# A half slot for the scales: squares, reciprocal root and broadcast of a block moved ahead, scans set round the emptying of x, one POOL subtraction in eight pieces

## The chip, the cores and the metric

One Trainium2 chip, all eight NeuronCores, one program on each. The metric is the device time in microseconds of the slowest core. The profile is one execution on the chip, and its views are those of the slowest of its cores, core 1. Engines are named as in the profile: PE is TensorE's matmuls, PEld its weight loads, DVE VectorE, ACT ScalarE, POOL GpSimd, SP SyncE, which issues the DMAs here.

## The reference, cut to what matters

One layer over 4096 positions of width 1024. After an RMS norm one projection gives two groups of channels: a convolution module, and an RWKV-7 time mixing with 8 heads of 64. What the change touches is the norm's scale for the projection and the recurrence:

```python
def rmsnorm(x, g):
    y = x * lax.rsqrt(jnp.mean(x * x, axis=-1, keepdims=True) + RMS_EPS)
    return y * g

def token_shift(p, mu):
    prev = jnp.pad(p, ((0, 0), (1, 0), (0, 0)))[:, :-1]
    return p + (prev - p) * mu

p = rmsnorm(x, pre_g) @ w_in
# r, k, v, z_r and the two low-rank inputs come from token_shift(p)
w_log = -jax.nn.softplus(-(w0 + jnp.tanh(wd) @ w_up)) - 0.5
decay = jnp.exp(-jnp.exp(w_log))
# the recurrence, one step per position and head:
sa = einsum('bhvk,bhk->bhv', state, -kk_t)
state = state * w_t + sa * (kk_t * a_t) + v_t * k_t
y = einsum('bhvk,bhk->bhv', state, r_t)
```

The output is the normed mixture through an output projection, normed again and added to x.

## The kernel before, in words

**Split over cores.** Each core owns 512 positions. `own_phase` computes what needs these alone (convolution, r, z). `state_phase` runs the recurrence over all 4096 positions that the core has to see, so each core repeats it. `y_phase` forms the outputs of the own positions, and `out_phase` the closing projection. The change lies in `state_phase` alone.

**Tiles, blocks and slots.** The state phase works on 32 tiles of 128 positions (two chunks of 64), and projects in 16 blocks of 256 positions, two tiles each. Its loop runs over slots `s` from -4 to 32. In slot `s` three tiles are in work: `e = s + 1` (its decays and keys are formed), `i = s` (the triangular inverse is built, levels 2, 4, 8, 16 and then 32), and `c = s - 1` (the state passes through it, one chunk after the other: y0, x0, s0, then y1, x1, s1). A block's nine projection units (24 matmuls of 128 x 256 each, operands split in a high and a low part) are spread over two slots: five in a slot with even `s`, four in one with odd `s`, cut into twelve portions (`fill(0)` to `fill(11)`) that stand between PE's other steps. The other engines have `hook(0)` to `hook(11)` at the same points, where they take a finished unit: DVE multiplies it by the scales (L1150), ACT forms the two shares of the token shift (`keep_unit`, L871 and L872), POOL adds them (`mix_unit`, L1032 to L1034).

**The order of the work** is written out by hand, engine by engine, and held together by semaphores. Each engine runs its own queue strictly in order. PSUM has six banks that all steps share in a ring: `slot_steps` lists the steps of a slot in order, and step n may be filled when step n - 6 has been drained. So the place of a step in that list says whose bank it takes. Of a slot's steps this matters below: bkT0, bkT1, x00, x01, kk, q2, s0, u2, y1 follow each other, so s0 takes the bank of bkT0 (drained by ACT, L926).

**The path of a block's x.** SP loads the transposed x of a block into `xt` (L796). ACT copies it to `xhi` at hook 4 of an even slot (L967), POOL subtracts that from `xt` into `xlo` in one instruction of 128 x 2048 elements (`low`, L1038). Then SP loads the same positions again, rows as they are, into the same room (L800). ACT squares them with a sum, in two halves (`square`, L864), in the following odd slot, at hooks 3 and 5. DVE turns the sums into a reciprocal root (`scales`, `rsqrt_steps`) in twelve small steps, one for each `tick()`: L1157, L152, L155, and three times L159, L162, L165. The ticks begin behind `turn(4)`; what is left, the two diagonal tiles (L1162), comes at the slot's end. PE multiplies these by ones to spread the scales over the partitions (step rs, L1560), last of all in the odd slot; ACT copies them to `rsb` (L1000), and DVE uses them for the block's units from the next slot on.

**The first half of a slot on DVE**, which the change also touches: the triangular matrix of tile i from step L (L1185 to L1191), A times k (L1202), the four scans over the decay logs (L1209, one for each pair of heads), the emptying of x (`take_x(0)`, L1216), rho (L1241, L1243), a unit's scaling (L1150), the emptying of q2 (`level_q(2)`, L1249), and the first state update (`take_state(0)`: L1227, then two halves L1232). PE's product for the state (s0, `form_state(0)`, line L1371 with B_K) waits for the emptied x; its next product for y (y1, `form_y(1)`, L1371 with A_Ak) waits for the state update. Lines L1387 and L1402 are PE's level products q and u (64 matmuls of 32 x 32 each), L1257 the emptying of u.

**POOL in a slot**: k0 (L1057), the decay logs (L1061), then km and the product of a and k (L1065 and L1067, as soon as ACT's L910 is done), the mask (L1083), the first state copy (`keep_state(0)`, L1077), two products for BK (L1099, L1100) behind hook 5, `low` in even slots, the second state copy.

## Time and profile before

| | us |
|---|---|
| median of three runs | 1636.8 (1625.04 to 1637.04) |
| the profiled execution, device time | 1631.5 |
| its span, first to last instruction, core 1 | 1629.7 |
| spans of the eight cores | 1601.9 to 1629.7 |
| mean granted clock of PE, eight cores (core 1: 0.849) | 0.849 to 0.877 |

Device time of the profiled execution is 1.8 us more than its span, and lies 5.3 us under the median of the runs. Durations below come from that execution. Start times in a timeline are us from the span's start; in brackets stands how long the engine had been idle and whose work ended the wait. "x4" in a row of a timeline is four instructions that follow each other. A row for a line gives shortest, median and longest duration in ns. The granted clock is PE's: 1.00 is 2.4 GHz throughout, and the level below it is half of that. In a window's row the columns are busy us and the number of instructions of PE, PEld, DVE, ACT and POOL, then the clock, the DMA engines' busy share and GB/s.

### The profile page before, as it was taken

What the parts mean: (1) busy time and instruction counts of PE and PEld (TensorE: products, weight loads), DVE (VectorE), ACT (ScalarE), POOL (GpSimd) and SP (SyncE); (2) the same over time, 40 slices, a digit from 0 to 9 for tenths busy, and PEclk for the clock granted to TensorE, in tenths of its full rate; (3) what the DMA queues carried; (4) which work ended last, traced back from release to release, by engine and by line L of the source; (5) the groups of instructions that cost most, each with busy time, mean ns of one, the idle gap of its engine ahead of it and who ended that gap; (6) DMA issues with size and microseconds to landing.
All of it is one profiled execution on the core that took longest, in us unless ns stands there. A gap on an engine that the chain in (4) does not pass through costs nothing. (4 is left out here: it accounts for less than half of the span.)

```text
span 1629.7 us, 69069 instructions; the slowest of 8 cores (1601.9 to 1629.7 us)
## 1 busy us (share of the span) xinstructions
PE 1352.0 (83%) x31034; PEld 1217.5 (75%) x31034; DVE 957.3 (59%) x1981; ACT 752.7 (46%) x1718; POOL 610.2 (37%) x801
## 2 busy tenths in 40 slices
PE   4787655999898989888998999889998999865958
PEld 3677545888788878778888888788888888754736
DVE  1799934455556656556555666556656655543172
ACT  3232234655455645445554555445556654411151
POOL 1465603544343535434343435344443533301040
PEclk8888766889798989989897999789999988755669
DMA  7311414110000001010000000000100111218311
GB/s 142 104 53 46 149 46 135 43 55 30 29 29 30 29 29 32 27 54 30 29 29 29 29 29 30 29 29 29 55 30 29 43 35 46 87 39 261 132 65 52
DMA packets 59814, 90.71 MB, mean 56 GB/s; under 512 B 34144, under 2 KB 37216, under 8 KB 57472
## 3 DMA queue, kind: packets, MB, share of 16 engines
q1 hardware_dynamic: 59520, 86.28, 17.2%
q8 instruction: 246, 4.03, 1.0%
q14 instruction: 48, 0.39, 0.1%
HBM read 72.62 MB, written 13.65 MB: 53 GB/s over the span
## 5 line engine op out<-in xcount | busy, mean ns | idle before, releaser
L1351 PE MATMUL b_pj<-b_x_hi,b_w_hi 128*128 128x256 f32 x1152 | 353.8, 307 | 35.0 <-DVE b_w_lo L1124 34.0
L1351 PE MATMUL b_pj<-b_x_lo,b_w_hi 128*128 128x256 f32 x1152 | 352.3, 306 | 0.0
L1351 PE MATMUL b_pj<-b_x_hi,b_w_lo 128*128 128x256 f32 x1152 | 351.9, 305 | 0.0
L1351 PEld LDWEIGHTS b_pj<-b_x_hi,b_w_hi 128*128 128x128 f32 x1152 | 234.0, 203 | 42.7 <-issue 26.5
L1351 PEld LDWEIGHTS b_pj<-b_x_lo,b_w_hi 128*128 128x128 f32 x1152 | 233.9, 203 | 5.0
L1351 PEld LDWEIGHTS b_pj<-b_x_hi,b_w_lo 128*128 128x128 f32 x1152 | 232.9, 202 | 5.3
L871 ACT ACTIVATE b_keep<-b_raw,b_mu 128x256 f32<-128x256 f32 x144 | 73.2, 508 | 302.2 <-DVE b_raw L1150 301.0
L1032 POOL COPY b_carry<-b_raw 128x1 f32<-128x1 f32 x144 | 29.9, 208 | 390.2 <-ACT b_raw L872 389.9
L593 PE MATMUL a_pj<-a_x_hi,a_w_hi 128*128 128x272 f32 x320 | 103.9, 325 | 48.1 <-DVE a_raw L547 28.1
L1150 DVE TENSOR_TENSOR b_raw<-b_pj,b_rs 128x256 f32<-128x256 f32 x144 | 60.1, 418 | 123.0 <-PE b_pj L1351 120.9
L1387 PE MATMUL b_bank<-b_U,b_L_T 32*32 32x16 f32 x8192 | 100.5, 184 | 31.9 <-DVE b_U L1257 21.5
L1387 PEld LDWEIGHTS b_bank<-b_U,b_L_T 32*32 32x32 f32 x8192 | 86.9, 111 | 51.9 <-DVE b_U L1257 27.1
L593 PEld LDWEIGHTS a_pj<-a_x_hi,a_w_hi 128*128 128x128 f32 x320 | 70.3, 220 | 51.5 <-issue 51.5
L1209 DVE TENSOR_TENSOR_SCAN b_log_W<-shape_consts_state,b_log_W 128x128 f32<-128x128 f32 x128 | 103.8, 870 | 4.7 <-POOL b_log_W L1061 3.7
L593 PE MATMUL a_pj<-a_x_hi,a_w_lo 128*128 128x272 f32 x320 | 101.3, 316 | 0.0
L593 PE MATMUL a_pj<-a_x_lo,a_w_hi 128*128 128x272 f32 x320 | 101.2, 316 | 0.0
L1232 DVE TENSOR_TENSOR b_X_V<-b_S_sum,b_W_end 64x256 f32<-64x256 f32 x126 | 92.6, 735 | 3.0
L1257 DVE TENSOR_TENSOR b_U<-b_U,b_bank 128x128 f32<-128x128 f32 x128 | 36.5, 285 | 95.5 <-PE b_bank L1402 95.3
L1033 POOL TENSOR_TENSOR b_mix<-b_raw,b_keep 128x255 f32<-128x255 f32 x144 | 91.5, 635 | 0.0
L1249 DVE TENSOR_TENSOR b_Q<-b_bank,shape_consts_state 128x128 f32<-128x128 f32 x128 | 36.7, 287 | 87.6 <-PE b_bank L1387 85.6
L1065 POOL TENSOR_TENSOR b_k_mod<-b_k_mod,b_mix 128x512 f32<-128x512 f32 x32 | 42.7, 1334 | 118.1 <-ACT b_k_mod L910 118.1
L1402 PE MATMUL b_bank<-b_Q,b_U_T 32*32 32x16 f32 x6144 | 78.7, 185 | 9.2 <-issue 8.8
(213 smaller groups left out, 3214.8 us busy)
## 6 DMA issues: line engine op xcount, KB each, us to landing
b_xT<-in_xT_seen SPq DMA_DIRECT2D x16, 1024.0 KB, 5.1
b_xT<-in_x_seen SPq DMA_DIRECT2D x16, 1024.0 KB, 5.1
a_w<-in_w_units SPq DMA_DIRECT2D x20, 512.0 KB, 3.6
out_w<-in_w_out SPq DMA_DIRECT2D x8, 512.0 KB, 14.8
b_mix<-in_w_prefix SPq DMA_DIRECT2D x5, 576.0 KB, 10.1
a_xT<-in_xT_own SPq DMA_DIRECT2D x4, 544.0 KB, 9.7
a_x<-in_x_own SPq DMA_DIRECT2D x1, 2048.0 KB, 15.0
own_mix<-a_mix SPq DMA_DIRECT2D x8, 256.0 KB, 2.6
```

The source lines that it names most:

```text
L593: last = pe.matmul(pj[b][h][:], w[:, st, kb], x[:, kb, hs], start=kb == 0 and n == 0, stop=kb == KB - 1 and n == 2)
L871: act.activation(keep[:, g % 2], raw[:, g % 2], ACT.Copy, scale=mq[:, o:o + 1])
L1033: pool.tensor_tensor(out[:, 1:], past[:, b, 0:RB - 1], keep[:, b, 1:], ADD)
L1065: pool.tensor_tensor(km[:], km[:], mixed_units(U_K, e, NP), MUL).then_inc(km_ready, 1)
L1150: v.tensor_tensor(raw[:, g % 2], pj[g % 2][:], rsb[:, m % 2], MUL).then_inc(raw_ready, 1)
L1209: last = v.tensor_tensor_scan(cum[:, p], cst("run"), cum[:, p], 0.0, MUL, ADD)
L1232: last = v.tensor_tensor(every_second(nxt, par), T[half(par)], bc(WE[half(par), c % 3, :, ck], HD), MUL)
L1249: ring.drained(v.tensor_tensor(Q[:], ring.blocks((f"q{b}", s), QB // 2), over(cst(f"level{b}"), NH), MUL), (f"q{b}", s))
L1257: ring.drained(v.tensor_tensor(cols, cols, u, ADD), (f"u{b}", s))
L1351: last = pe.matmul(pj[g % 2][:], w[:, kb, cs], x[:, m % 2, kb], start=kb == 0 and n == 0, stop=kb == KB - 1 and n == 2)
L1387: last = pe.matmul(out[rows, j], LD[rows, j], cols[rows, j], start=True, stop=True)
L1402: last = pe.matmul(out[rows, j], ut[rows, j], Q[rows, j], start=True, stop=True)
```

## The change

The squares of a block are taken at the end of the even slot (`squares`, behind hook 11) instead of at hooks 3 and 5 of the odd one; those of block 0 ahead of the loop. DVE's ticks begin behind the last scan and end ahead of `level_u(8)`, where the diagonals are now made. Step rs stands behind vT in the list of steps and in PE's order, and ACT's copy of it behind that of vT. DVE empties x (`take_x(0)`) behind the first scan; the other three follow. POOL waits for the scans (`cum_ready`) before L1065 and L1067. `low` becomes eight subtractions of 128 x 256 elements, of which the last raises the semaphore.

```diff
--- before.py
+++ after.py
@@ -640,8 +640,8 @@
     steps = [("lora_w", e), ("lora_a", e), ("L", i), ("ak0", i), ("ak1", i), ("y0", c), ("bkT0", i), ("bkT1", i),
              ("x00", c), ("x01", c), ("kk", e),
              ("q2", i), ("s0", c), ("u2", i), ("y1", c), ("q4", i), ("x10", c), ("x11", c), ("u4", i), ("q8", i),
-             ("s1", c and s < tiles), ("u8", i), ("q16", i), ("vT", i), ("u16", i), ("q32", i), ("d32", i),
-             ("rs", s % 2 and 0 <= (s + 3) // 2 < tiles // 2)]
+             ("s1", c and s < tiles), ("u8", i), ("q16", i), ("vT", i), ("rs", s % 2 and 0 <= (s + 3) // 2 < tiles // 2),
+             ("u16", i), ("q32", i), ("d32", i)]
     return [name for name, there in steps if there]
 
 
@@ -854,14 +854,14 @@
         def _(act):
             ch = Chain(act, ech)
             act.wait_ge(g_loaded, 16)
-            def square(m, j):
-
-                if j == 0:
-                    act.wait_ge(n_loaded, 16 * (m + 1))
-                    if m >= 1:
-
-                        act.wait_ge(rs_ready, 2 * m)
-                act.activation(xn[:, j], xn[:, j], ACT.Square, accum_out=ss[:, 0, j:j + 1]).then_inc(ss_ready, 1)
+            def squares(m):
+
+                act.wait_ge(n_loaded, 16 * (m + 1))
+                if m >= 1:
+
+                    act.wait_ge(rs_ready, 2 * m)
+                for j in range(2):
+                    act.activation(xn[:, j], xn[:, j], ACT.Square, accum_out=ss[:, 0, j:j + 1]).then_inc(ss_ready, 1)
 
             def keep_unit(m, o):
                 g = m * NU + o
@@ -954,9 +954,6 @@
                 if has_c:
                     ring.wait_filled(act, ("y1", s))
                     ring.drained(act.activation(Y[:, 1], ring.whole(("y1", s)), ACT.Copy), ("y1", s))
-                squared = s % 2 and 0 <= (s + 3) // 2 < blocks
-                if squared:
-                    square((s + 3) // 2, 0)
                 hook(4)
                 m = (s + 4) // 2
                 if s % 2 == 0 and 0 <= m < blocks:
@@ -966,8 +963,6 @@
                         act.wait_ge(pj_filled, (m - 1) * NU)
                     act.activation(xhi[:, m % 2], xt[:], ACT.Copy).then_inc(hi_ready, 1)
                 hook(5)
-                if squared:
-                    square((s + 3) // 2, 1)
                 hook(6)
                 hook(7)
                 hook(8)
@@ -978,6 +973,9 @@
                         other = mine(1 - ck)
                         last = act.activation(XV[other, i % 2, ck], ring.heads(("vT", s))[other], ACT.Copy)
                     ring.drained(last, ("vT", s))
+                if ("rs", s) in ring.at:
+                    ring.wait_filled(act, ("rs", s))
+                    ring.drained(act.activation(rsb[:, (s + 3) // 2 % 2], ring[("rs", s)][:, 0:RB], ACT.Copy), ("rs", s))
                 hook(9)
                 if 0 <= s + 2 < tiles:
                     lora_tanh(s + 2)
@@ -994,10 +992,8 @@
                         last = act.activation(QO[quad(par, 1)], ring.blocks(("q32", s), QB)[quad(par, 1)], ACT.Copy)
                     ring.drained(last, ("q32", s))
                 hook(11)
-                if ("rs", s) in ring.at:
-                    m = (s + 3) // 2
-                    ring.wait_filled(act, ("rs", s))
-                    ring.drained(act.activation(rsb[:, m % 2], ring[("rs", s)][:, 0:RB], ACT.Copy), ("rs", s))
+                if s % 2 == 0 and s > first_slot and 0 <= m < blocks:
+                    squares(m)
 
             slot(first_slot)
             for kb in range(KB):
@@ -1005,6 +1001,7 @@
                 act.activation(whi[:, kb], wst[kb], ACT.Copy, scale=gcol[:, kb:kb + 1]).then_inc(whi_ready, 1)
             act.wait_ge(c_loaded, 16 * n_consts)
             act.wait_ge(setup, 2)
+            squares(0)
             for s in slots[1:]:
                 slot(s)
 
@@ -1035,7 +1032,9 @@
 
             def low(m):
                 pool.wait_ge(hi_ready, m + 1)
-                pool.tensor_tensor(xlo[:, m % 2], xt[:], xhi[:, m % 2].bitcast(F32), SUB).then_inc(lo_ready, 1)
+                for kb in range(KB):
+                    last = pool.tensor_tensor(xlo[:, m % 2, kb], xt[:, kb], xhi[:, m % 2, kb].bitcast(F32), SUB)
+                last.then_inc(lo_ready, 1)
 
             def slot(s):
                 e, i, c = s + 1, s, s - 1
@@ -1061,6 +1060,7 @@
                     pool.tensor_scalar(cum[:], cum[:], -KAPPA / 2, -KAPPA / 2, MUL, ADD).then_inc(aff_ready, 1)
                 hook(0)
                 if has_e:
+                    pool.wait_ge(cum_ready, e + 1)
                     pool.wait_ge(t1_ready, e + 1)
                     pool.tensor_tensor(km[:], km[:], mixed_units(U_K, e, NP), MUL).then_inc(km_ready, 1)
                     pool.wait_ge(k0_ready, e + 1)
@@ -1203,11 +1203,14 @@
                                                    over(cst("before")[half(ck)], NP), MUL)
                         ring.drained(last, (f"ak{par}", s))
                 hook(0)
-                if has_e:
-                    v.wait_ge(aff_ready, e + 1)
-                    for p in range(NP):
+                def scan(p):
+
+                    if has_e:
+                        if p == 0:
+                            v.wait_ge(aff_ready, e + 1)
                         last = v.tensor_tensor_scan(cum[:, p], cst("run"), cum[:, p], 0.0, MUL, ADD)
-                    last.then_inc(cum_ready, 1)
+                        if p == NP - 1:
+                            last.then_inc(cum_ready, 1)
 
                 def take_x(ck):
 
@@ -1232,9 +1235,13 @@
                         last = v.tensor_tensor(every_second(nxt, par), T[half(par)], bc(WE[half(par), c % 3, :, ck], HD), MUL)
                     last.then_inc(S_ready, 1)
 
+                scan(0)
                 hook(1)
                 if has_c:
                     take_x(0)
+                for p in range(1, NP):
+                    scan(p)
+                tick()
                 if has_e:
                     ring.wait_filled(v, ("kk", s))
                     r3 = rho[:, e % 3]
@@ -1242,6 +1249,7 @@
                     ring.wait_drained(v, ("kk", s))
                     v.reciprocal(r3, r3).then_inc(rho_ready, 1)
                 hook(2)
+                tick()
 
                 def level_q(b):
                     if level_runs(s):
@@ -1288,15 +1296,23 @@
                 level_q(2)
                 if has_c:
                     take_state(0)
+                tick()
                 hook(3)
+                tick()
                 level_u(2)
+                tick()
                 hook(4)
                 turn(2)
+                tick()
                 level_q(4)
+                tick()
                 if has_c:
                     take_x(1)
+                tick()
                 hook(5)
+                tick()
                 level_u(4)
+                tick()
                 hook(6)
                 turn(4)
                 tick()
@@ -1304,30 +1320,20 @@
                 tick()
                 if has_c:
                     take_state(1)
-                tick()
                 hook(7)
-                tick()
+                for _ in steps:
+                    pass
                 level_u(8)
-                tick()
                 hook(8)
                 turn(8)
-                tick()
                 level_q(16)
-                tick()
                 form_A()
-                tick()
                 hook(9)
                 level_u(16)
-                tick()
                 turn(16)
-                tick()
                 hook(10)
-                tick()
-                tick()
                 hook(11)
                 level_d()
-                for _ in steps:
-                    pass
 
             for s in slots:
                 slot(s)
@@ -1546,12 +1552,6 @@
                     for p in range(NP):
                         last = pe.transpose(ring.pairs(("vT", s))[:, p], vv[:, p], cst("ident"))
                     ring.filled(last, ("vT", s))
-                fill(9)
-                level_u(16)
-                fill(10)
-                off_q()
-                fill(11)
-                off_d()
                 if ("rs", s) in ring.at:
                     m = (s + 3) // 2
                     pe.wait_ge(rs_ready, 2 * m + 2)
@@ -1559,6 +1559,12 @@
                     for j in range(2):
                         last = pe.matmul(ring[("rs", s)][:, j * P:(j + 1) * P], cst("ones"), diag[:, j], start=True, stop=True)
                     ring.filled(last, ("rs", s))
+                fill(9)
+                level_u(16)
+                fill(10)
+                off_q()
+                fill(11)
+                off_d()
 
 
             early = projections(first_slot + 2)
```

## Rows read from the trace of the kernel before

**Rows 1.** Busy us, share, instructions by engine; page, part 1
```profile
PE 1352.0 (83%) x31034; PEld 1217.5 (75%) x31034; DVE 957.3 (59%) x1981; ACT 752.7 (46%) x1718; POOL 610.2 (37%) x801
```

**Rows 2.** Who waited for whom: us in total, times, longest
```profile
PE b_bank L1371 <- DVE b_X_V L1216: 37.2, 30, 2.2
...
PE b_bank L1560 <- DVE b_diag L1162: 29.4, 15, 2.9
...
PE b_bank L1387 <- DVE b_U L1257: 21.5, 27, 1.1
```

**Rows 3.** Timeline of PE, two slots: start, us, work, [idle before]
```profile
717.30 0.69 PE L1371 MATMUL b_bank<-b_X_V,b_B_K 128*64 128x64 f32 x16 [1.62 <-DVE b_X_V L1216]
...
733.74 0.73 PE L1387 MATMUL b_bank<-b_U,b_L_T 32*32 32x16 f32 x64 [1.05 <-DVE b_U L1257]
...
742.14 0.93 PE L1560 MATMUL b_bank<-b_diag,shape_consts_state 128*128 128x128 f32 x4 [1.95 <-DVE b_diag L1162]
...
751.13 0.68 PE L1449 MATMUL b_bank<-b_Y,b_inverse_T 64*64 64x64 f32 x16
...
755.32 0.69 PE L1371 MATMUL b_bank<-b_X_V,b_B_K 128*64 128x64 f32 x16 [0.90 <-DVE b_X_V L1216]
...
757.96 0.69 PE L1371 MATMUL b_bank<-b_X_V,b_A_Ak 128*64 128x64 f32 x16
...
770.63 0.73 PE L1387 MATMUL b_bank<-b_U,b_L_T 32*32 32x16 f32 x64 [1.11 <-DVE b_U L1257]
```

**Rows 4.** Windows: stretch, busy and count by engine, PE's clock, DMA
```profile
1220.50:1254.50 34.00, 29.54 (x920) 26.51 (x914) 23.97 (x61) 20.14 (x50) 14.32 (x25) 1.00 0.11 35
...
852.70:891.00 38.30, 33.98 (x917) 30.57 (x914) 23.92 (x61) 20.11 (x50) 14.46 (x25) 0.84 0.09 31
...
304.00:1397.00 1093.00, 992.46 (x27561) 900.31 (x27560) 658.51 (x1549) 586.94 (x1432) 454.61 (x686) 0.91 0.10 34
```

**Rows 5.** Timeline of DVE, odd slot, its second half
```profile
729.15 1.18 DVE L1157 TENSOR_SCALAR b_ss<-b_ss 128x2 f32<-128x2 f32 x1 [1.00 <-ACT b_xT L864]
...
741.12 0.97 DVE L1162 TENSOR_SCALAR b_diag<-shape_consts_state,b_ss 128x128 f32<-128x128 f32 x2
```

**Rows 6.** Line L152: ns min/median/max, first and last start
```profile
L152 DVE TENSOR_SCALAR b_ss<-b_ss x16: 169/1120/1210, 269.6 to 1314.3; 128x2 int32<-128x2 int32 x16
```

**Rows 7.** Timeline of ACT, odd slot
```profile
707.40 1.14 ACT L894 ACTIVATE b_log_W<-b_bank,b_vec 128x128 f32<-128x128 f32 x4 [0.34 <-PE b_bank L1473]
...
714.41 1.05 ACT L926 ACTIVATE b_B_K<-b_bank 128x512 f32<-128x512 f32 x2
...
721.81 1.05 ACT L864 ACTIVATE b_xT<-b_xT 128x1024 f32<-128x1024 f32 x1
```

**Rows 8.** DMAs of line L800, from issue to landing
```profile
DMA to landing us min/median/max: 4.8/5.1/6.7
```

**Rows 9.** Timeline of DVE, odd slot, its first half
```profile
713.14 3.26 DVE L1209 TENSOR_TENSOR_SCAN b_log_W<-shape_consts_state,b_log_W 128x128 f32<-128x128 f32 x4
...
718.50 1.18 DVE L1232 TENSOR_TENSOR b_X_V<-b_S_sum,b_W_end 64x256 f32<-64x256 f32 x2
```

**Rows 10.** Line L1209: ns min/median/max
```profile
L1209 DVE TENSOR_TENSOR_SCAN b_log_W<-shape_consts_state,b_log_W x128: 390/425/1520, 288.4 to 1406.8; 128x128 f32<-128x128 f32 x128
```

**Rows 11.** Timeline of POOL, odd slot
```profile
712.87 1.26 POOL L1065 TENSOR_TENSOR b_k_mod<-b_k_mod,b_mix 128x512 f32<-128x512 f32 x1 [3.07 <-ACT b_k_mod L910]
...
714.09 1.40 POOL L1067 TENSOR_TENSOR b_tanh_a<-b_tanh_a,b_k 128x512 f32<-128x512 f32 x1
```

**Rows 12.** Line L1232: ns min/median/max
```profile
L1232 DVE TENSOR_TENSOR b_X_V<-b_S_sum,b_W_end x126: 417/422/2923, 346.1 to 1460.5; 64x256 f32<-64x256 f32 x126
```

**Rows 13.** Timeline of POOL, even slot
```profile
764.65 4.56 POOL L1038 TENSOR_TENSOR b_x_lo<-b_xT,b_x_hi 128x2048 fp32r<-128x2048 f32 x1
```

**Rows 14.** Timeline of DVE, even slot
```profile
766.60 3.33 DVE L1232 TENSOR_TENSOR b_X_V<-b_S_sum,b_W_end 64x256 f32<-64x256 f32 x2
```

**Rows 15.** Line L1077: ns min/median/max
```profile
L1077 POOL TENSOR_TENSOR b_S<-b_S_sum,b_W_end x63: 611/615/912, 348.2 to 1461.0; 128x256 f32<-128x256 f32 x63
```

## The prediction, made before the changed kernel ran

> **What bounds the kernel now.** I read the busy table of the page first: PE is busy 1352 us of a span of 1629.7, DVE 957, ACT 753 and POOL 610 [rows 1]. So PE is the engine to look at, and the question is where it stands still. The chain that ended last reaches back over the closing projection alone, so it says nothing of the slot loop; the table of waits does. In that loop PE stands still for three reasons: 29.4 us for the scales at the end of odd slots, 37.2 us for the emptying of x ahead of the state product, 21.5 us for the emptying of a level product [rows 2]. Together 88 us, some 5.4% of the span. I then took two neighbouring slots of core 1, the slowest, and laid the engines beside each other: an odd one (706.2 to 743.0) and an even one (743.0 to 777.8). There the waits are 1.62 (state product), 1.05 (level 16) and 1.95 us (scales) in the odd slot, 0.90 and 1.11 us in the even one [rows 3]. They come back with nearly these sizes in every pair, 15 pairs in all.
>
> The second thing to see is PE's clock. The loop from 304 to 1397 us ran at a mean granted clock of 0.91 [rows 4], a mix of the two levels, 2.4 and 1.2 GHz. Two odd slots with the same work took 34.00 us at 1.00 and 38.30 at 0.84 [rows 4]. In 38.30 us at 0.84 the low level held 38.3 x 0.16 x 2 = 12.3 us and cost 4.3: 0.35 us lost for each us at the low level. Over the loop that is 1093 x 0.09 x 2 = 197 us low, and 69 us lost.
>
> **The scales (rs).** In odd slots DVE makes the reciprocal root in twelve small steps spread over the slot's second half, then two diagonal tiles at its very end (741.12, 0.97 us) [rows 5], and PE, which has finished its last level at 740.2 (742.14 less its wait), waits 1.95 us for them [rows 3]. The squares come half a slot earlier in the new order, the steps start behind the scans, the diagonals stand behind the second state update, and PE's product with them behind the transposes of v, some 2 us after the diagonals can be ready. PE's four matmuls remain; the wait goes, in 15 slots: 29 us. What could be late next is DVE's start into the following slot, but it waits for PE there. Bounds: 25 to 29.
>
> What the move costs: the two diagonals (1 us) now stand ahead of the emptying of level 8, which already ends late in this slot. But two of the steps that stood there, 1.18 and 1.12 us long (the second by its median) for two columns [rows 5, 6], leave with them; alone such a step needs 0.17. They sat out POOL's two products for BK. In their place come a last small step and the state update, which will sit out the same two products. So I leave the 1.05 us of the odd slot as it is. Bounds: 0.4 us better or worse, 6 us over 15 slots.
>
> The squares are two activations, 1.05 us and a short read of the sum each [rows 7], 2.3 us together. Before they stood where ACT was idle. Now they stand at the end of the even slot, behind the mixing of its last unit, so ahead of the next slot's tanh L894, for which ACT was free only 0.34 us early [rows 7]. All that ACT does in the first half of the odd slot moves by 2.0 us. Queued there are the tanhs, y, k squared, km, the copy of A and the emptying of bkT0 and bkT1 (L926, first half done at 714.95). The state product s0 takes the bank that bkT0 had (six steps ahead in the ring), so in the odd slot it can't start before 714.95 + 2.0 = 716.95, where it now starts at 717.30 [rows 3]. The x of the block lands 4.8 to 6.7 us after its issue [rows 8], behind POOL's subtraction, which ends some 8 us before the squares want it; that is hidden, with 1 to 3 us to spare.
>
> **Scans round the emptying of x.** The four scans take 3.26 us (713.14) [rows 9]. Yet the shortest scan is 0.39 us, the longest 1.52 [rows 10], and POOL's L1065 and L1067 (1.26 and 1.40 us) begin within the same stretch [rows 11]: two of the four scans each sit out one of them. Alone, four scans take some 1.3 us. The change lets POOL's two products wait for the scans, so 1.9 us leave DVE's path in each slot, and puts the emptying of x (two operations, 0.8 us: from the scans' end at 716.40 to PE's start of s0 at 717.30, less a tenth) behind the first scan instead of behind the fourth. In the odd slot x is then empty at 714.3 and PE could start s0 at 715.7; as shown, ACT holds it until 716.95. In the even slot the 0.90 us go.
>
> Waits move, though, not only vanish. Behind s0 come ten projection matmuls, u2 and y1, and y1 needs the state update (L1232), the last of DVE's chain: even slot, 755.32 to 757.96 [rows 3]. Without the wait PE is at y1 at 757.06. DVE gets x at 751.8, when its product is done (751.13 and 0.68) [rows 3], empties it until 752.6 and is through the other three scans at 753.8; s0, now from 754.4 to 755.1, then sets the sum (L1227, some 0.4 us) and the update's start, 755.6. But POOL's two products now start with the end of the scans, 753.8, and hold until 756.5. The update's two halves, 0.42 us each when alone [rows 12], stood beside POOL's L1083 before (1.18 us instead of 0.84) [rows 9]; now the first sits out L1067, the second L1083, and y1 can start at 757.6. Of 0.90 us 0.4 is left. In the odd slot s0 at 716.95 gives y1 0.35 us earlier, with the state update ready by then. Sum: 15 x (0.35 + 0.4) = 11 us. Bounds: all 37 us if the update meets no product of POOL; 22 us lost if both its halves sit out a full one (1.4 us each, y1 0.75 us later than now in 30 slots).
>
> The Trainium skill bears on this, in SBUF — State Buffer, section Who interferes with whom: a DVE instruction with two inputs in SBUF contends with a GpSimd instruction that reads SBUF, and whoever starts first keeps the ports for its whole instruction. By that rule the scans are freed, and the added wait moves the same block onto the state update, which has two such inputs too; the trace agrees, since both scans and L1232 are stretched to the end of POOL's instruction. That the update then decides is a rival below.
>
> **POOL's subtraction in eight pieces.** L1038 runs 4.56 us in one go [rows 13], and DVE's update at 766.60 takes 3.33 us instead of 0.85 [rows 14], to just behind its end; so level 8 is emptied late and PE waits 1.11 us at 770.63 [rows 3]. A piece has 128 x 256 elements, as L1077 has, 0.61 us [rows 15]: eight take 4.6 to 5.0 us. In between DVE gets its turn, as scans do between L1065 and L1067. The two halves then wait at most 0.6 us each: 2.0 us, 1.3 less, more than the wait. 11 us over the even slots (half of the 21.5 [rows 2]). Bounds: 0 if POOL's pieces never let DVE in, 12. POOL's 0.4 us more are hidden: POOL is busy 610 us of the span [rows 1], and next in its queue is the mixing of a unit that PE has yet to finish.
>
> **Slots behind the last block.** Two slots without projections hang on the same DVE chain: 1 to 2 us each, 3 together. Bounds 0 to 5.
>
> **The clock.** The idle time of PE goes from 88 to about 37 us. That it falls with idle time I can't read from these rows: the slot at 1.00 had the same kind of waits. I take a third of the 69 us, 23. Bounds: 0 and 60; nothing suggests that less idle time costs clock, but the eight cores, with the same work, have mean clocks from 0.849 to 0.877, and 0.02 is 15 us either way.
>
> **Sum.** 29 + 0 + 11 + 11 + 3 + 23 = 77 us. The profiled execution took 1631.5 us, so 1554.5; the median of the runs is 1636.8, 5.3 above it: 1560 us.
>
> **Rivals.**
> - The clock gives nothing back and the odd slot stays bound by ACT: 1636.8 - 54 = 1583. For it: the waits at s0 and level 16 remain in odd slots (1.3 and 1.05 us), and the clock falls with those too. Against: the wait at the end is the longest. Chance 0.22.
> - The clock comes back nearly whole (60 us instead of 23), the rest as summed: 1523. For it: one slot with all its waits ran at 1.00. Chance 0.13.
> - The two products of POOL hold up the state update in full in both slots (the rule above): 11 us gained become 22 lost, 1593. For it: L1232 is already stretched by the shorter L1083. Against: DVE reaches it when the first product is over. Chance 0.10.
> - POOL's pieces follow each other so closely that DVE waits for all eight: 11 us stay, 1571. Against: the scans slip in between two products. Chance 0.08.
> - The change doesn't do what it says, since the squares come so late that the steps end behind the old place: only pieces and scans count, 1610. Chance 0.03.
> - Slower: ACT decides. The squares wait for x; each us that x lands behind the squares' turn moves ACT's whole chain and with it y, s0 and the scans of the odd slot. From 7 to 8 us of landing on it costs PE one for one; from some 12 us on (5 us lost in each of 15 pairs, 75 us) the gain is eaten up, and at 14 us the kernel takes 1660. The longest landing here is 6.7 [rows 8]. Chance 0.03.
> - My forecast: 0.41.
>
> About 1% (16 us) can be told from no change. Faster by more than that are all but the slower one and some part of the one before it: 0.93; within 1%: 0.05; slower: 0.02. The range: 1530 leaves out most of the case of 1523, 1600 takes in those of 1571, 1583 and 1593; outside are 0.2.
>
> **What would show it.** Right: no wait of PE at the product of the scales (L1560's); scans of 0.4 us throughout, some 50 us busy together (128 of 0.4); a new wait of PE at y1 in even slots, with the state update stretched to the end of L1067; in odd slots a wait of 1.2 to 1.4 us at s0, now put down to ACT's emptying of bkT0; L1232 never over 1.1 us beside the eight pieces; 1.05 us at level 16 in odd slots only; the loop's clock at 0.93 to 0.95. Wrong: y1 waits of over 1.5 us, tanhs of ACT that wait for x's landing, or a clock that stays at 0.91.

## The result, and the profile after

The changed kernel takes 1499.99 us in the median of four runs (1491.14 to 1503.44), against 1634.17 for the kernel before beside it: 0.918 of its time, with a 95% interval of 0.912 to 0.924. The forecast was 1560 with a range of 1530 to 1600, so the sign was right and the size was not: the kernel is 60 us faster than forecast, and 30 us below the low end of the range. The profiled execution took 1491.14 us, 140 less than the one before, where the sum said 77; by the medians it is 134. A die of the chip is at times in a slower state with a lower clock: the medians here are of all runs, the ratios of those outside that state.

In the new kernel L1377, L1393 and L1408 are PE's products that were L1371, L1387 and L1402; the scans are L1211, the emptying of x L1219, the state update L1235, the emptying of u L1265 and the pieces L1036. The busy row of the page, to be laid beside [rows 1]; it is that of core 0, now the slowest core:

```profile
PE 1264.3 (85%) x31034; PEld 1141.0 (77%) x31034; DVE 892.0 (60%) x1981; ACT 748.2 (50%) x1718; POOL 633.6 (43%) x913
```

PE has as many matmuls as before and is busy for 88 us less (94 on core 1). No instruction of PE was taken out; a busy time that falls with the same work is PE's clock. Half of the gain and more stands in this one row. The window of the loop says it directly, core 1, columns as in [rows 4] (there the loop had 0.91):

```profile
304.00:1270.00 966.00, 924.90 (x28154) 839.27 (x28151) 603.47 (x1584) 594.59 (x1463) 480.46 (x796) 0.99 0.12 39
```

What PE still waited for on core 1, to be laid beside [rows 2]:

```profile
PE b_bank L1377 <- DVE b_X_V L1235: 10.1, 18, 1.4
PE b_bank L1377 <- ACT b_B_K L926: 8.8, 13, 0.7
...
PE b_bank L1522 <- ACT b_W_inv L905: 7.0, 1, 7.0
PE b_bank L1393 <- DVE b_U L1265: 6.7, 14, 0.8
...
PE b_bank L1560 <- DVE b_diag L1162: 0.2, 1, 0.2
```

The scales' product (L1560) waited 29.4 us and now 0.2. The 37.2 us at s0 have become 8.8 us behind ACT, in odd slots, and 10.1 us at y1 behind the state update. The level products fell from 21.5 to 6.7. One new wait stands in the first slot: 7.0 us for ACT, whose squares of block 0 now stand ahead of the loop. Two slots of PE's timeline, an odd one (713.4 to 744.1) and an even one (744.1 to 776.1), the counterpart of [rows 3]:

```profile
723.91 0.69 PE L1377 MATMUL b_bank<-b_X_V,b_B_K 128*64 128x64 f32 x16 [0.70 <-ACT b_B_K L926]
...
737.31 0.73 PE L1393 MATMUL b_bank<-b_U,b_L_T 32*32 32x16 f32 x64 [0.54 <-DVE b_U L1265]
...
738.46 0.61 PE L1560 MATMUL b_bank<-b_diag,shape_consts_state 128*128 128x128 f32 x4
...
754.14 0.69 PE L1377 MATMUL b_bank<-b_X_V,b_B_K 128*64 128x64 f32 x16
...
757.22 0.69 PE L1377 MATMUL b_bank<-b_X_V,b_A_Ak 128*64 128x64 f32 x16 [0.35 <-DVE b_X_V L1235]
```

Where there were 1.62, 1.05 and 1.95 us in the odd slot there are 0.70, 0.54 and nothing; in the even one 0.90 and 1.11 have become 0.35 at y1. DVE in the odd slot, the diagonals, and then DVE and POOL in the even one, in order of time:

```profile
736.22 0.84 DVE L1162 TENSOR_SCALAR b_diag<-shape_consts_state,b_ss 128x128 f32<-128x128 f32 x2
```
```profile
754.83 1.30 POOL L1067 TENSOR_TENSOR b_tanh_a<-b_tanh_a,b_k 128x512 f32<-128x512 f32 x1
...
755.33 1.83 DVE L1235 TENSOR_TENSOR b_X_V<-b_S_sum,b_W_end 64x256 f32<-64x256 f32 x2
...
756.08 0.80 POOL L1083 TENSOR_TENSOR b_L_mask<-shape_consts_state,b_rho_heads 128x256 f32<-128x256 f32 x1
...
763.88 5.96 POOL L1036 TENSOR_TENSOR b_x_lo<-b_xT,b_x_hi 128x256 fp32r<-128x256 f32 x8
...
765.97 1.88 DVE L1235 TENSOR_TENSOR b_X_V<-b_S_sum,b_W_end 64x256 f32<-64x256 f32 x2
```

Read the first update (755.33): two halves in 1.83 us, where two alone take 0.84 [rows 12]. By the single records the first half ends 0.28 us behind L1067 and the second 0.28 us behind L1083: each sits out one product, as the forecast had it. The second update (765.97) stands inside the eight pieces and takes 1.88 us, where it took 3.33 beside the one long subtraction [rows 14]. The eight pieces take 5.96 us instead of 4.56 [rows 13]: a piece takes 0.74 us in the median, and the two that DVE's halves meet take 0.92 and 0.94. By line over the whole kernel:

```profile
L1036 POOL TENSOR_TENSOR b_x_lo<-b_xT,b_x_hi 128x256 fp32r<-128x256 f32 x128 | 100.9, 826 | 2.3 <-ACT b_x_hi L964 2.3
...
L1211 DVE TENSOR_TENSOR_SCAN b_log_W<-shape_consts_state,b_log_W 128x128 f32<-128x128 f32 x128 | 47.2, 412 | 9.5 <-POOL b_log_W L1060 7.6
```

The scans take 47.2 us together (columns: busy, mean ns | idle before), 412 ns each, where one took 870 on the mean before.

The account of the loop was made over all eight cores from the trace's records, from the start of the second slot's lora product to that of the thirty-first, the mean of the cores:

| us | before | after | less |
|---|---|---|---|
| length of this stretch | 1049.6 | 917.2 | 132.4 |
| PE's idle time put down to another engine | 80.4 | 21.1 | 59.3 |
| PE's idle time put down to issue | 19.7 | 13.3 | 6.4 |
| the rest, by difference: the same work at another clock | 949.5 | 882.8 | 66.7 |
| time below the full clock | 163.9 | 4.0 | 159.9 |

66.7 us for 159.9 us is 0.42 us for each us below the full clock; the forecast had 0.35. Outside this stretch the first slot costs 3.4 us more and the end 4 less.

### The profile page after: what moved, and what is told of

Read it like the earlier page. It is cut to its first block and busy times, and to the rows that moved or that the text cites. A ratio compares the mean times of both kernels' runs of the same rounds, so it can differ in the third digit from the quotient of the medians.

```text
span 1489.4 us, 69213 instructions; the slowest of 8 cores (1473.0 to 1489.4 us)
## 1 busy us (share of the span) xinstructions
PE 1264.3 (85%) x31034; PEld 1141.0 (77%) x31034; DVE 892.0 (60%) x1981; ACT 748.2 (50%) x1718; POOL 633.6 (43%) x913
## 5 line engine op out<-in xcount | busy, mean ns | idle before, releaser
L1357 PE MATMUL b_pj<-b_x_hi,b_w_hi 128*128 128x256 f32 x1152 | 340.1, 295 | 38.9 <-POOL b_x_lo L1036 33.1
L1357 PE MATMUL b_pj<-b_x_lo,b_w_hi 128*128 128x256 f32 x1152 | 340.1, 295 | 0.3 <-issue 0.3
L1357 PE MATMUL b_pj<-b_x_hi,b_w_lo 128*128 128x256 f32 x1152 | 339.7, 295 | 0.0
L1357 PEld LDWEIGHTS b_pj<-b_x_hi,b_w_hi 128*128 128x128 f32 x1152 | 221.6, 192 | 44.6 <-POOL b_x_lo L1036 33.3
L1357 PEld LDWEIGHTS b_pj<-b_x_hi,b_w_lo 128*128 128x128 f32 x1152 | 221.6, 192 | 5.1 <-issue 0.4
L1357 PEld LDWEIGHTS b_pj<-b_x_lo,b_w_hi 128*128 128x128 f32 x1152 | 221.6, 192 | 4.7
L1029 POOL COPY b_carry<-b_raw 128x1 f32<-128x1 f32 x144 | 35.3, 245 | 289.0 <-ACT b_raw L872 288.6
L1065 POOL TENSOR_TENSOR b_k_mod<-b_k_mod,b_mix 128x512 f32<-128x512 f32 x32 | 40.8, 1274 | 172.6 <-DVE b_log_W L1211 169.4
L1393 PEld LDWEIGHTS b_bank<-b_U,b_L_T 32*32 32x32 f32 x8192 | 83.3, 107 | 27.8 <-DVE b_U L1265 10.4
L1393 PE MATMUL b_bank<-b_U,b_L_T 32*32 32x16 f32 x8192 | 96.5, 182 | 9.5 <-DVE b_U L1265 7.0
L1036 POOL TENSOR_TENSOR b_x_lo<-b_xT,b_x_hi 128x256 fp32r<-128x256 f32 x128 | 100.9, 826 | 2.3 <-ACT b_x_hi L964 2.3
L1235 DVE TENSOR_TENSOR b_X_V<-b_S_sum,b_W_end 64x256 f32<-64x256 f32 x126 | 90.4, 717 | 3.0
L456 POOL TENSOR_TENSOR a_w_lo<-a_w,a_w_hi 128x1024 fp32r<-128x1024 f32 x20 | 52.4, 2624 | 90.7 <-ACT a_w_hi L374 90.7
L1408 PE MATMUL b_bank<-b_Q,b_U_T 32*32 32x16 f32 x6144 | 76.1, 182 | 9.3 <-issue 9.0
## 6 DMA issues: line engine op xcount, KB each, us to landing
a_xT<-in_xT_own SPq DMA_DIRECT2D x4, 544.0 KB, 10.1
```

What stands on the lines that cost most here:

```text
L456: pool.tensor_tensor(wlo[:, st], wst[:, st], whi[:, st].bitcast(F32), SUB).then_inc(wlo_ready, 1)
L1036: last = pool.tensor_tensor(xlo[:, m % 2, kb], xt[:, kb], xhi[:, m % 2, kb].bitcast(F32), SUB)
L1065: pool.tensor_tensor(km[:], km[:], mixed_units(U_K, e, NP), MUL).then_inc(km_ready, 1)
L1235: last = v.tensor_tensor(every_second(nxt, par), T[half(par)], bc(WE[half(par), c % 3, :, ck], HD), MUL)
L1357: last = pe.matmul(pj[g % 2][:], w[:, kb, cs], x[:, m % 2, kb], start=kb == 0 and n == 0, stop=kb == KB - 1 and n == 2)
L1393: last = pe.matmul(out[rows, j], LD[rows, j], cols[rows, j], start=True, stop=True)
```

## The experiments

Sixteen kernels ran, on three chips, each beside runs of the kernel before. The first question was the clock, since that term was the one far off.

### Does the idle time bring the clock down?

**d_all**: the kernel before, in which PE fills its long waits with matmuls of no use, of 256 columns each, and does so ahead of the wait: 14 ahead of the scales' product, 6 or 12 ahead of s0, 8 ahead of level 16. No engine gets done earlier; only PE isn't idle.

```diff
# cut: the conditions, the place ahead of level 16 and the moved wait for the bank are left out
+    dummies(("rs", s), 14)
     pe.wait_ge(rs_ready, 2 * m + 2)
...
+    dummies((f"s{ck}", s), (6, 12)[s % 2])
     for par in range(2):
         ring.wait_drained(pe, (f"x{ck}{par}", s))
```

> The kernel before, with PE's three waits filled by work whose result nobody reads (matmuls 128x256 on constant weights into the bank of the step that follows: 14 ahead of rs, 6 or 12 ahead of s0, 8 ahead of level 16). No wait of the chain is shortened. Theory A (PE's clock falls because PE stands idle, and most of what the change gave beyond its waits is the clock): granted clock in the loop 0.97 or more where it was 0.91, time 1565 to 1595. Rival (the clock has another cause, and filled waits change nothing): clock 0.90 to 0.93, time 1630 to 1650.

Measured: 1587.55 us, ratio 0.974 (0.970 to 0.978). The kernel does more work than before, waits for the same things, and is some 43 us faster. So idle time of PE costs clock here; this is shown, not argued. The same window of core 6, before and in d_all:

```profile
304.00:1270.00 966.00, 873.94 (x24275) 793.34 (x24279) 586.18 (x1383) 525.42 (x1280) 406.66 (x608) 0.91 0.09 32
```
```profile
304.00:1270.00 966.00, 944.68 (x26471) 860.72 (x26471) 625.96 (x1461) 553.50 (x1348) 433.30 (x644) 0.99 0.10 34
```

The low level holds 22 us of the loop in the mean of the cores, where it held 163. The gain isn't all of the 67 us: in the loop 124 of the 164 us below the full clock are still there, but some 100 of them at 0.81 and not at half; the last section shows this level.

**d_rs**: only the scales' wait filled, 14 matmuls. It is the longest wait of all, and the obvious suspect.

> The kernel before with only the wait at rs filled (14 matmuls of 128x256 that nobody reads, ahead of PE's wait). Nothing in the chain gets shorter. A1: the low level falls from some 160 to 60 to 90 us, 1634 - 30 to 45: 1590 to 1605. A2: 130 us or more stay low, 1618 to 1630.

Measured: 1628.23 us in ten runs, ratio 0.996 (0.993 to 0.999), a gain of 6 us, though the longest idle time of all was gone. That is in the range of A2; the low level holds 127 us of the loop in place of 163. What PE waited for at s0 on core 1 is 40.1 us in place of 37.2:

```profile
PE b_bank L1371 <- DVE b_X_V L1216: 40.1, 29, 2.0
```

**d_s0**: the other half of d_all: the waits at s0 and level 16 filled, that of the scales left open (`dummies` at those two places only).

> The kernel before with the waits at s0 and level 16 filled (6 or 12, and 8 matmuls), the one at rs left idle; the counterpart of the kernel with rs alone filled, which gained 7 us. Theory A3 (each wait of 1.6 us and more brings the clock down by itself, so filling one of two leaves the other): low level in the loop some 70 to 90 us where it was 146, 1600 to 1612. Rival A4 (the waits at s0 are the ones that count, rs hardly does): low under 40 us, 1585 to 1597.

Measured: 1605.27 us, ratio 0.984 (0.981 to 0.987). That is 0.6 of d_all's gain, with fifteen waits of 1.95 us still there. The time is in the range of A3, while the low level holds 51 us of the loop, 47 of them between 300 and 1200 us: fewer than A3 had and more than A4. Together the two say that no single wait of a slot is the cause: each long one brings the clock down by itself. Their effects nearly add up, 36 us of low level less in d_rs and 112 in d_s0 against 141 in d_all.

**t5 and t9**: a dose. They start from the changed kernel without its scales part (u_rs below), in which the scales' wait of 1.95 us is the one long wait that is left, and shorten it with 5 or 9 useless matmuls:

```diff
+    ring.before_fill(pe, ("rs", s))
+    dummies(("rs", s), 5)
     pe.wait_ge(rs_ready, 2 * m + 2)
-    ring.before_fill(pe, ("rs", s))
```

> The changed kernel without its scales part (1569.6 us, low clock 76 us in the loop, one wait of 1.95 us in each odd slot), 5 of TensorE's products of 256 columns with no use put into that wait, so that 1.4 us of it are left. Theory 'a wait of 1.6 us or more brings the clock down, a shorter one doesn't': nearly all of the low clock is gone, 1540 to 1550 us. Rival 'the low time goes with the sum of idle time': a quarter of the way, 1560 to 1567 us. Rival 'the waits only shift': no change, 1567 to 1573.

> The same with 9 such products, about 1.0 us of the wait left. Theory of one long wait: as with 5, 1540 to 1550 us. Rival of the sum: half of the way, 1553 to 1560 us. Rival of shifted waits: no change.

Measured: 1559.43 us with 5, ratio 0.950 (0.944 to 0.956), and 1552.37 with 9, 0.949 (0.943 to 0.955), against 1569.61, 0.960 (0.956 to 0.964) for u_rs. The waits at the scales on core 1, u_rs, t5 and t9 in turn:

```profile
PE b_bank L1569 <- DVE b_diag L1165: 30.3, 15, 3.1
```
```profile
PE b_bank L1574 <- DVE b_diag L1165: 18.6, 15, 3.5
```
```profile
PE b_bank L1574 <- DVE b_diag L1165: 10.8, 15, 2.0
```

Fifteen waits have shrunk from 1.95 us in the median to 1.16 and 0.58, more than the 1.4 and 1.0 us that the expectations had planned for. Between 300 and 1200 us the low level held, as the mean of the eight cores, 71 us in u_rs, 48 in t5, 29 in t9 and 4 in the changed kernel. The theory that waits from 1.6 us on do all the harm wanted 1540 to 1550 from t5 already; it falls. The times lie just under the two ranges of the rival of the sum. The loss goes down with the waits step by step, but a dose changes their length and their sum together. Other kernels show that the sum alone doesn't set it: between 300 and 1200 us the waits over 0.3 us add up to 71 us in d_rs and 70 in u_rs, and the low level holds 110 and 71. In time t5 and t9 can't be told apart; in the clock they can.

How a fall looks in u_rs on core 1: 1.95 us of idle time end at 719.50, and the window from 720.90 on has half the clock, while the one with most of the wait in it still had all of it.

```profile
719.50 0.71 PE L1569 MATMUL b_bank<-b_diag,shape_consts_state 128*128 128x128 f32 x4 [1.95 <-DVE b_diag L1165]
```
```profile
716.50:719.30 2.80, 1.06 (x36) 0.81 (x34) 2.07 (x5) 1.01 (x3) 0.90 (x4) 1.00 0.00 0
720.90:724.20 3.30, 3.30 (x100) 2.90 (x101) 0.51 (x2) 2.17 (x8) 0.62 (x1) 0.50 0.02 5
```

I counted in the trace's records, on all cores, after how many waits of PE a fall of the clock to the low level began within a few us. Two waits close together can both be credited with one fall, and the counts move with how near a fall has to be (for the long waits before, between 0.63 and 0.81 of them), so it is a table of tendencies:

| wait of PE, us | before | u_rs | t5 | t9 | after |
|---|---|---|---|---|---|
| 1.6 and more | 150 of 219 | 80 of 114 | 9 of 20 | 12 of 20 | 0 of 4 |
| 1.2 to 1.6 | 13 of 27 | 19 of 38 | 12 of 19 | 11 of 27 | 1 of 6 |
| 0.8 to 1.2 | 26 of 199 | 29 of 149 | 44 of 293 | 14 of 161 | 3 of 38 |
| 0.3 to 0.8 | 12 of 154 | 11 of 288 | 9 of 228 | 17 of 411 | 5 of 393 |

This also explains the row that had misled me. A slot of the kernel before, with all its waits, had run at 1.00 [rows 4]; a good part of the long waits, a fifth at least, pass without a fall, so such slots must turn up, and one of them is no evidence that waits are harmless.

### What is each part worth?

Three kernels are the changed one with one part undone, three are the kernel before with that part alone.

```diff
# u_piece: the changed kernel, the subtraction in one instruction again (s_piece: the reverse, on the kernel before)
-                for kb in range(KB):
-                    last = pool.tensor_tensor(xlo[:, m % 2, kb], xt[:, kb], xhi[:, m % 2, kb].bitcast(F32), SUB)
-                last.then_inc(lo_ready, 1)
+                pool.tensor_tensor(xlo[:, m % 2], xt[:], xhi[:, m % 2].bitcast(F32), SUB).then_inc(lo_ready, 1)
# u_scans: the scans in one run ahead of take_x(0), POOL's new wait gone (s_scans: the reverse)
-                scan(0)
+                for p in range(NP):
+                    scan(p)
                 hook(1)
...
-                for p in range(1, NP):
-                    scan(p)
...
-                    pool.wait_ge(cum_ready, e + 1)
```

u_rs takes back everything else of the diff: the squares at hooks 3 and 5, the old ticks, rs as the last step (s_rs: the reverse).

> The changed kernel without its scales part (squares, steps, diagonals and rs at their old places). Both theories: the wait of 1.95 us at rs is back in 15 odd slots, 29 us. Theory A: the clock falls behind these waits too, 0.94 to 0.97, and costs 15 to 30 us more: 1540 to 1560. Rival (each wait costs only itself): 1525 to 1535 at a clock of 0.99.

> The changed kernel with its scans in one run ahead of the emptying of x and without POOL's wait for them. Both: scans of 1.4 us beside POOL's products are back, and the waits at s0 (1.6 and 0.9 to 1.0 us), 20 to 25 us. Theory A: clock 0.94 to 0.97, 10 to 30 us more: 1530 to 1555. Rival: 1520 to 1526 at 0.99.

> The changed kernel with POOL's subtraction in one piece. Both: the state update of 3.3 us and the wait of 1.1 us at level 16 are back in even slots, 17 us: 1515 to 1520. Theory A: a wait of 1.1 us seldom lowers the clock (0.97 to 0.99), 0 to 10 us more, up to 1528. Rival: 1515 to 1518.

> The kernel before with the scales part alone (squares, steps, diagonals and rs ahead); scans and POOL's subtraction as before. Theory A1 (the wait at rs is what brings the clock down, the shorter ones seldom do): 29 us of waits and 40 to 50 us of clock go, 1555 to 1568. Rival A2 (every wait of 1 to 1.6 us brings it down too): the low level still holds 100 us or more of the loop, 1572 to 1590. Rival of additive parts: what the part was worth on top of the others (70 us), 1565.

> The kernel before with the scans part alone (scans round the emptying of x, POOL's two products behind them). Waits fall by some 20 us. A1: the wait at rs keeps the clock low (some 120 to 140 us at the low level), so 1634 - 20 - 10 to 20: 1594 to 1606. A2: with the waits at s0 gone half of the low stretches go, 1575 to 1590.

> The kernel before with POOL's subtraction in eight pieces alone. Waits fall by 10 to 12 us. A1: clock nearly as before, 1617 to 1624. A2: 1605 to 1615.

| part | taken back from the changed kernel | put alone into the kernel before |
|---|---|---|
| scales | 1569.61, ratio 0.960 (0.956 to 0.964) | 1539.87, 0.943 (0.938 to 0.948) |
| scans | 1526.38, 0.934 (0.928 to 0.939) | 1584.95, 0.971 (0.967 to 0.975) |
| pieces | 1515.63, 0.928 (0.925 to 0.931) | 1615.31, 0.987 (0.983 to 0.992) |

u_rs came out slower than both of its expectations and s_rs faster than all three; u_scans lies at the end of the range in which each wait costs only itself, u_piece in both of its ranges, s_scans in that of A2 and s_piece at its end.

In ratios to the kernel before the three parts are worth 0.042, 0.016 and 0.010 from above and 0.057, 0.029 and 0.013 from below; the whole is 0.082. From below they add up to more than the whole, from above to less: each part gets rid of waits whose cost in clock the others then can't win again, and what is left after two parts costs little clock. Put in alone all three give more than the waits that the forecast had for them: 93 us for 29, 47 for 11, 20 for 11. In the scales part the clock is the larger half (between 300 and 1200 us the low level held 146 us before and holds 23 in s_rs, 52 us at the price above), and there was a second thing in it. PE's waits in s_rs, core 1:

```profile
PE b_bank L1373 <- DVE b_X_V L1216: 19.2, 17, 2.2
...
PE b_bank L1389 <- DVE b_U L1261: 13.7, 19, 1.2
...
PE b_bank L1373 <- ACT b_B_K L926: 9.1, 13, 0.7
```

The odd slots' 1.62 us at s0 are 0.7 here too, with the scans unmoved. The squares push all of ACT's first half of an odd slot 2 us back, in the changed kernel as in this one; ACT in the odd slot of the former:

```profile
714.20 1.04 ACT L864 ACTIVATE b_xT<-b_xT 128x1024 f32<-128x1024 f32 x1
...
716.40 1.14 ACT L894 ACTIVATE b_log_W<-b_bank,b_vec 128x128 f32<-128x128 f32 x4
```

L910 then ends later, POOL's L1065 and L1067, which wait for it, start behind the scans, and DVE has its path free in the odd slots without any new wait. The forecast had seen ACT's delay as a cost alone.

### What in the scans part does the work?

**s_wait**: the kernel before and one line, POOL's wait; the scans stay in one run.

```diff
+                    pool.wait_ge(cum_ready, e + 1)
                     pool.wait_ge(t1_ready, e + 1)
```

> The kernel before with one line more: POOL waits for the scans ahead of L1065 and L1067. The scans stay in one run ahead of the emptying of x. Theory W (what the scans part gives comes from keeping POOL's products off the scans): scans of 0.4 us, no wait at s0 over 0.5 us, the rs wait of 1.95 us stays: about what the whole scans part gave, 1578 to 1592. Rival I (it comes from emptying x behind the first scan): 1605 to 1630.

Measured: 1573.99 us, ratio 0.967 (0.962 to 0.971), as good as the whole scans part alone. A line that only makes an engine wait takes 55 us off. The scans in that kernel, and in u_wait (below) without the wait (ns, shortest/median/longest):

```profile
L1210 DVE TENSOR_TENSOR_SCAN b_log_W<-shape_consts_state,b_log_W x128: 394/399/427, 288.1 to 1345.3; 128x128 f32<-128x128 f32 x128
```
```profile
L1210 DVE TENSOR_TENSOR_SCAN b_log_W<-shape_consts_state,b_log_W x128: 391/425/1542, 289.2 to 1267.5; 128x128 f32<-128x128 f32 x128
```

Free of POOL no scan takes over 0.43 us; beside POOL's products the longest takes 1.54.

**u_inter**: the changed kernel with its wait, the four scans in one run ahead of the emptying of x.

> The changed kernel with its four scans in one run ahead of the emptying of x; POOL still waits for them. Theory W: x would be empty by 9.1 us of the slot, PE wants it at 9.8: 1497 to 1506, no difference. Rival I: waits at s0 are back, 1512 to 1525.

Measured: 1494.83 us, ratio 0.916 (0.912 to 0.919), the same as the changed kernel. While POOL waits, emptying x three scans earlier, 1.2 us, is worth nothing.

**u_wait**: the changed kernel without the wait.

> The changed kernel without the one added wait of POOL (for the scans' end), the scans still standing round the emptying of x. Theory W (the wait does the work of the scans part): 1520 to 1530 us, as the kernel without the whole scans part (1526). Rival (with the squares half a slot ahead, POOL is late by itself and the wait is passed at once): 1495 to 1505 us.

Measured: 1509.65 us, ratio 0.922 (0.917 to 0.927): between the two expectations, 10 us above the median of the changed kernel, with intervals that overlap. The scans tell more than the time. Of a slot's four, 1.8 in an odd and 1.0 in an even slot take over 0.7 us here (mean of the cores); in u_scans, with neither the wait nor the new order, it is 0.3 and 2.0. So the scans that now stand behind the emptying of x meet POOL's products again in the odd slots too. It costs less than in u_scans, since x is emptied ahead of them: PE's 17.5 us at s0 behind DVE (mean of the cores in the loop) are gone. Without wait and without the new order it was 1526, with either of them 1495 and 1510.

### What is late next?

**b_act**: in the changed kernel ACT empties bkT0 and bkT1 ahead of its copy of A, so that s0 in the odd slot need not wait for it.

> The changed kernel with ACT's emptying of bkT0 and bkT1 ahead of its copy of A, so that s0's bank is free 1.7 us sooner; the wait of 0.70 us at s0 in odd slots should go. If PE takes it all: 0.7 x 15 = 10 us, 1487 to 1492. If the state update, held to the end of L1067, is what then decides (y1 wanted at 12.2 us of the slot, ready at 12.7): 2 to 4 us, 1495 to 1499.

Measured: 1496.01 us, ratio 0.915 (0.912 to 0.919), which can't be told from the changed kernel. PE on core 1:

```profile
PE b_bank L1377 <- DVE b_X_V L1235: 15.4, 29, 1.4
...
PE b_bank L1393 <- DVE b_U L1265: 8.5, 17, 0.7
```

ACT's 8.8 us are gone, and 5 of them are back one step later, at y1.

**b_all**: b_act, and in addition POOL's two products wait for the first state update, and three of DVE's ticks move to behind `turn(4)`.

```diff
+                    if has_c:
+                        pool.wait_ge(S_ready, 2 * c + 1)
```

> The changed kernel, with ScalarE emptying bkT0 and bkT1 ahead of its copy of A, two of VectorE's ticks of the state moved behind the turns, and POOL waiting for the first half of the state update ahead of its product with the run's scale. If the waits of y1 that are left (0.35 us in an even slot, 5.5 to 11 us in a whole run) stand on the state update beside POOL's product, they go and the time is 1483 to 1491 us against 1496 for the kernel with ScalarE's order alone; if POOL's later product makes the decays late for the scaled keys, those products of TensorE wait instead and it is 1500 or more.

Measured: 1543.02 us, ratio 0.939 (0.934 to 0.945), some 40 us worse than b_act by the ratios and 47 by the medians. That is a miss on the bad side, and not at the products that the expectation feared for. The waits at y1 went from 15.4 to 2.3 us, as meant, but:

```profile
PE b_bank L1394 <- DVE b_U L1267: 29.7, 24, 3.1
```

The level product waits up to 3.1 us for DVE, where the longest was 0.7, and the loop's clock on core 1 is back at 0.96. What held DVE, in an even slot of core 1:

```profile
387.46 5.55 POOL L1036 TENSOR_TENSOR b_x_lo<-b_xT,b_x_hi 128x256 fp32r<-128x256 f32 x8
```
```profile
388.70 5.03 DVE L1237 TENSOR_TENSOR b_X_V<-b_S_sum,b_W_end 64x256 f32<-64x256 f32 x2
```

The second state update slips in between the pieces in the changed kernel (1.88 us above). Here its first half waited until the last piece was done. Counted on all cores, 53 of 104 such updates have a half of over 1.6 us, up to 4.59; in the changed kernel and in b_act it is none of 104. Of the 47 level waits of over 2 us, 41 come right behind such an update. So eight pieces don't let DVE in by themselves; whether they do depends on how the two engines meet, and b_all shifted that. The ticks stand in odd slots alone and these updates in even ones, which speaks for POOL's new wait as what shifted it, but the two weren't separated. What it shows besides is the price: in sum 24 us of y1 and level waits grew to 32 on core 1, and the time by 40 to 47, as the low level between 300 and 1200 us went from 5 us in b_act to 46. Nothing that ran beats the changed kernel by more than its measurement is uncertain.

## Why the prediction was wrong

By its own steps, with the loop's account above:

- **The clock, 23 us: wrong, and the larger part of the miss.** The step was "I take a third of the 69 us", for want of evidence that the clock falls with idle time. Measured: 66.7 us, 44 of the 63 us that the sum fell short by; 8 more are waits and 6 are issue time. The 69 us were well priced (164 us at 0.42 is 69); the third was not: of some 164 us at the low level 4 were left. That is above even the upper bound of 60 that the step gave; d_all, d_s0, t5 and t9 show the mechanism. The rival in which the clock comes back nearly whole had a chance of 0.13 and said 1523, and even this is 23 us too high, since the waits gave more as well.
- **The scales' wait, 29 us: right.** 29.4 became 0.2; the diagonals are done at 737.06 and PE's product starts at 738.46, behind that of vT.
- **Level 16 in the odd slot, unchanged at 1.05: wrong.** It is 0.54 there, and the level waits together fell from 21.5 to 6.7 us, where the forecast had taken off 11.
- **s0 in the odd slot, bound by ACT: right as a mechanism, 0.70 us instead of the 1.25 worked out.** The wait is put to L926, as said. PE starts s0 10.5 us behind the slot's start, where the forecast had 10.75, and is there itself at 9.8 instead of 9.5.
- **y1 in the even slot: right.** 0.35 us of a new wait against 0.5, with the update stretched to the ends of L1067 and L1083. The Trainium skill says in SBUF — State Buffer, section Who interferes with whom, that whoever starts first keeps the ports for its whole instruction; by that rule the trace agrees: freed of POOL a scan takes 0.41 us, without the wait up to 1.54, and the two halves of L1235, moved beside POOL's products, take 1.83 in place of 0.84 and end just behind them. The rival that rested on it (1593) needed both halves to sit out a full product of 1.3 us; DVE starts 0.5 us into the first, and behind it comes the short L1083 (0.80 us).
- **The pieces: right for this kernel, 11 us forecast for the wait.** Alone they are worth some 20 us and on top of the rest 16, clock included. Their price was mis-sized: 5.96 us in place of 4.6 to 5.0, mostly since a piece takes 0.74 us where L1077 took 0.61, and for 0.4 us since two pieces wait for DVE as DVE waits for a piece. It is hidden on POOL. The rival in which DVE waits for all the pieces (1571, 0.08) didn't come true here; in b_all DVE did wait for several pieces or all that were left in half of the even slots, so that it gets its turn is no property of the pieces alone.
- **Waits in all: 51 us of the sum against 59.** Near enough.
- **Not seen:** the first slot, 3.4 us, where the squares of block 0 stand in front of ACT's first tanh.

So the range missed by the clock: the end of 60 us was named, and 1530 left it outside, on the word of one slot. With every other term as forecast, the clock alone would have given 1516.

## What to carry to other kernels

Where PE is the bound and its mean clock is under 1, put a price on the idle time twice: once as time, and again as clock, in this kernel 67 us beside 59. To learn it ahead of a change, fill all of the waits with useless matmuls and time that, since filling the longest alone gave 6 us; with all of them filled it was 43 of the 67 us here. Where two engines hold each other up, first let the less urgent one wait: one line did as much as a new order of work. But look at what the delayed engine meets next: b_all, with a second such line, was 40 us slower than b_act.

## What the runs showed of the hardware

The clock has a third level in these records. In d_all, whose PE is hardly ever idle, cores 2 (die 0) and 6 (die 1) had in the same stretch:

```profile
900.00:1200.00 300.00, 299.17 (x7605) 275.25 (x7606) 182.61 (x422) 159.84 (x390) 127.24 (x186) 0.81 0.10 32
```
```profile
900.00:1200.00 300.00, 292.41 (x8101) 266.16 (x8100) 190.97 (x453) 165.50 (x401) 131.40 (x197) 0.98 0.11 35
```

For 300 us the record of core 2 says 0.81, which is neither 0.5 nor 1, and PE gets 7605 matmuls done where core 6 gets 8101. Between 300 and 1200 us d_all held this level for 74 us on cores 0 and 1 and for some 328 on cores 2 and 3, and never on die 1; s_piece held it for some 328 us on cores 4 and 5, 389 on 6 and 7, and 0 to 25 on die 0. So one die has more of it than the other, and within a die it goes by pairs of cores. It isn't bound to one die: s_wait held it for 44 to 49 us on die 0 and 169 to 259 on die 1. The Trainium skill tells of it in TensorE: Matmul & The Clock Gate, section Seeing it yourself: a peak-current limiter takes the whole die to 13/16 once three of its cores run dense matmuls. The 0.81 agrees with that; the pairs of one die with different times don't. Nor is dense work on all cores enough: the changed kernel, in its profiled execution, keeps PE busy for 923 to 928 of 966 us on every core and stays at 0.99 or 1.00 of the clock, while s_piece, whose PE idles much more, spent a third and more of its loop at 0.81 on one die. Two other executions of the changed kernel have mean clocks down to 0.891, where the profiled one has at least 0.905; whether that is this level no kept trace tells. What sets it off here stays open. So a kernel whose waits are filled, as d_all, can win its clock at one level and lose a part of it at the other.
